# Two orders of TensorE work and one order of GpSimd work changed in a fused delta-net, attention and expert layer

## The edit

Three edits. In GpSimd's loop over units the fetch of unit u+4 and the scatter of unit u now stand ahead of the extra gate and down loads. On TensorE the row sum of tile 3 moves from the fourth step of item 10 to directly behind the row sum of tile 2, after item 9, and both stand behind the wait for 6 finished exponentials (3 for each tile) where the first waited for 3. And at the start of the delta stage the transposes of v no longer have half of the four side steps ahead of them.

```diff
@@ gpsimd, loop over units
             for u in range(UNITS):
-                load_extra(KIND_G, u + 4)
                 if u + 4 < UNITS:
                     fetch(u + 4)
+                spread(u)
+                load_extra(KIND_G, u + 4)
                 load_extra(KIND_D, u + 2)
-                spread(u)
                 load_extra(KIND_U, u + 4)
@@ tensor, loop over items
-                    if i == 10 and k == 3:
-                        pe.wait_ge(dec_done, 6)
-                        row_sums(3)
...
                 if i == 9:
-                    pe.wait_ge(dec_done, 3)
+                    pe.wait_ge(dec_done, 6)
                     row_sums(2)
+                    row_sums(3)
@@ tensor, start of the delta stage
             inv_turn(0)
-            side(PRE_STEPS[0] // 2)
             pe.wait_ge(ob_lo_done, TT)
             v_turn(0)
-            side(PRE_STEPS[0] - PRE_STEPS[0] // 2)
+            side(PRE_STEPS[0])
```

## The computation

```python
# branch A, the chunked gated delta rule (chunks of 64, 4 heads of 128)
G = jnp.cumsum(g, axis=-1)
decay = jnp.exp(jnp.where(causal, G[..., :, None] - G[..., None, :], -jnp.inf))
a_mat = jnp.where(strict, beta[..., :, None] * kk * decay, 0.0) + jnp.eye(CHUNK, dtype=f32)
sol = lax.linalg.triangular_solve(a_mat, rhs, left_side=True, lower=True, unit_diagonal=True)
# branch B, sliding-window attention over chunks: o_b
# feed-forward: top-1 of 4 groups, top-2 of its 4 experts, for each of 16 experts
act = jax.nn.silu(jnp.einsum('td,edf->tef', t, w_gate[e])) * jnp.einsum('td,edf->tef', t, w_up[e])
out = out + jnp.einsum('tef,efd->td', act * combine[:, e, None], w_down[e])
```

## The kernel as it stood

| what | value |
|---|---|
| median of 3 runs | 689.78 us (688.68 to 690.39) |
| profiled execution, its time / its span | 690.39 us / 688.7 us |
| TensorE matmul (PE) busy | 643.5 us, 93% |
| VectorE (DVE) busy | 472.4 us, 69% |
| ScalarE (ACT) busy | 396.5 us, 58% |
| GpSimd (POOL) busy | 168.7 us, 24% |
| chain that ended last, by engine | PE 89%, DVE 6%, DMA 2% |
| mean granted clock of TensorE | 0.965 |

### Profiler output for the unedited kernel

How to read it: one execution, slowest core, us unless ns; L and a number is a source line. 1 busy time by engine, 2 the same in 40 slices (tenths; PEclk the granted TensorE clock), 3 DMA queues, 4 the chain that set the end, 5 groups by cost and what they waited for, 6 DMA issues and landing times.

```text
span 688.7 us, 9262 instructions
## 1 busy us (share of the span) xinstructions
PE 643.5 (93%) x3376; PEld 538.8 (78%) x3376; DVE 472.4 (69%) x781; ACT 396.5 (58%) x673; POOL 168.7 (24%) x216
## 2 busy tenths in 40 slices
PE   5999999999999999999999998999999999999920
PEld 4688878788888888988888886788888888888810
DVE  4868995364621444424674657999999999999727
ACT  7428584255634332335352255288889898888623
POOL 7000007993000000000000001234644545445110
PEclk9999999999999999999999998699999999999975
DMA  8533335213222221111325805668687787876345
GB/s 270 167 101 80 62 79 149 64 61 77 65 63 63 62 62 61 62 62 62 122 64 202 345 32 197 193 194 277 211 284 259 232 289 240 305 251 218 106 157 227
DMA packets 73744, 104.63 MB, mean 152 GB/s; under 512 B 31649, under 2 KB 53218, under 8 KB 73570
## 3 DMA queue, kind: packets, MB, share of 16 engines
q1 hardware_dynamic: 60928, 95.57, 42.4%
q0 software_dynamic: 12672, 8.43, 4.0%
q10 hardware_dynamic: 98, 0.03, 0.0%
HBM read 123.90 MB, written 17.83 MB: 206 GB/s over the span
## 4 chain that ended last, share of the span: by engine, by line
PE 89%; DVE 6%; DMA 2%; ACT 1%; issue 1%; SPq 0%; POOLq 0%; DVEq 0%; ACTq 0%
PE bank L1628 24%; PE bank L1630 23%; PE bank L1629 23%; PE bank L2052 3%; PE bank L1780 2%; DMA expert_rows<-expert_rows_hbm 1%; PE bank L1686 1%; PE bank L1970 1%; PE bank L1799 1%; PE bank L1839 1%; PE bank L1849 1%; PE bank L1812 1%; PE bank L1635 1%; PE bank L2068 1%; DVE rank_onehot L1504 1%
## 5 line engine op out<-in xcount | busy, mean ns | idle before, releaser
L1628 PE MATMUL bank<-h_hi,w_hi 128*128 128x512 f32 x304 | 124.5, 410 | 1.6 <-DVE h_lo L1091 1.6
L1630 PE MATMUL bank<-h_hi,w_lo 128*128 128x512 f32 x304 | 119.6, 393 | 0.0
L1629 PE MATMUL bank<-h_lo,w_hi 128*128 128x512 f32 x304 | 119.4, 393 | 0.0
L1388 DVE TENSOR_TENSOR gate_up_lo<-ew_raw,gate_up_hi 128x1024 fp32r<-128x1024 f32 x92 | 108.4, 1220 | 5.2 <-ACT gate_up_hi L967 5.2
L703 POOL DMA_INDIRECT unit_tokens<-ffn_rows,row_index x23 | 29.7, 1292 | 277.9 <-DVE row_index L1512 266.2
L1069 DVE TENSOR_TENSOR w_lo<-w_raw,w_hi 128x2048 fp32r<-128x2048 f32 x26 | 59.7, 2296 | 48.6 <-ACT w_hi L758 48.5
L967 ACT ACTIVATE gate_up_hi<-ew_raw 128x1024 fp32r<-128x1024 f32 x92 | 91.9, 1052 | 0.7 <-DMA ew_raw<-in_w_up,extra_weight_rows 0.7
L1628 PE MATMUL bank<-gate_up_hi,unit_in_hi 128*128 128x512 f32 x184 | 76.9, 418 | 0.6 <-DVE unit_in_lo L1539 0.6
L1630 PE MATMUL bank<-gate_up_hi,unit_in_lo 128*128 128x512 f32 x184 | 73.1, 397 | 0.0
L1629 PE MATMUL bank<-gate_up_lo,unit_in_hi 128*128 128x512 f32 x184 | 72.9, 396 | 0.0
L1628 PEld LDWEIGHTS bank<-h_hi,w_hi 128*128 128x128 f32 x304 | 57.7, 190 | 13.6 <-issue 1.5
(11 more groups left out here) (364 smaller groups left out, 1291.9 us busy)
## 6 DMA issues: line engine op xcount, KB each, us to landing
w_raw<-in_w_in SPq DMA_DIRECT2D x16, 1024.0 KB, 5.2
ew_raw<-in_w_gate SPq DMA_DIRECT2D x32, 512.0 KB, 6.5
ew_raw<-in_w_up SPq DMA_DIRECT2D x32, 512.0 KB, 6.1
ew_raw<-in_w_down SPq DMA_DIRECT2D x32, 512.0 KB, 5.9
w_raw<-in_w_out SPq DMA_DIRECT2D x4, 1024.0 KB, 5.1
expert_rows<-expert_rows_hbm SPq DMA_DIRECT2D x8, 512.0 KB, 7.6
x_T<-in_x SPq DMA_DIRECT2D x4, 512.0 KB, 5.2
w_raw<-in_w_in SPq DMA_DIRECT2D x8, 256.0 KB, 4.3
```

The source lines that it names most:

```text
L1388: dve.tensor_tensor(dst, eraw[slot][:, :], hi.bitcast(F32), ALU.subtract).then_inc(elo_done, 1)
L1628: pe.matmul(out_ap, lhs_hi, rhs_hi, start=first, stop=False)
L1629: pe.matmul(out_ap, lhs_hi, rhs_lo, start=False, stop=False)
L1630: return pe.matmul(out_ap, lhs_lo, rhs_hi, start=False, stop=last)
```

## Timing with the edit

Change in run time: +0.97%.

The kernel with the change takes 696.04 us (median of 6 runs, 694.57 to 698.7) against 689.64 us before in the same comparison: ratio 1.0097, 95% interval 1.0067 to 1.0126, or 6.7 us slower. The prediction was 692.2 us with a range up to 694.4 us.

What follows compares the result with a forecast made beforehand. TensorE, busy 93% of the span and heading the chain of waits, was taken as the bound. 689.8 us plus 1.5 (row sums) plus 0.9 (transposes of v), with GpSimd at 0, gave 692.2 us, range 690.2 to 694.4.

Steps and rivals of the forecast that it cites:

- GpSimd's new order: GpSimd's loop over units: the extra gate load stands behind the scatter, which waits for the unit's output; counted as 0.
- the two TensorE terms: TensorE's row sums and transposes of v: new idle of 1.5 us and some 0.9 us.
- The wait of the row sums: TensorE after item 9: waiting for tile 1's last exponential, issue moves from 85.29 to about 86.8, 1.5 us new idle.
- that of the transposes of v: TensorE, delta stage: 1.2 us idle for the attention output's low part, 0.23 us waited later anyway, some 0.9 us left.
- The prediction's other outcome: TensorE: waits vanish in later slack or joining saves as much switching, 689.6 us; within 0.3% was given 0.40.
- the mechanism of the GpSimd edit, up to ScalarE: Extra units: the gate load behind the scatter lands after ScalarE wants it; ScalarE and VectorE slip by about 1 us.
- how late they are: Gate loads of an extra unit: land near 495 and 496.5, ScalarE wants them at 494.24; slip about 1 us.
- that TensorE absorbs the slip: TensorE in an extra unit: up-weights ready roughly 2 us early absorb the slip of about 1 us; cost 0.
- that one unit stands for all: Extra units: the GpSimd cost of 0 was argued from one unit, its output ready at 488.45.

## Afterwards

### Why the prediction was wrong

The direction was right, the size was not: 2.4 us were forecast and 6.7 us measured. The main cause of the slowdown is GpSimd's new order, which the prediction counted as 0. Alone it makes the kernel 3.9 us slower (ratio 1.0057, interval 1.0032 to 1.0081); the stretch from the first to the last down product grows from 200.1 to 203.7 us. The gathers of gate weights for the extra units now stand behind a scatter that waits for a unit's output, and so they come too late for ScalarE. With only the gate gathers put back ahead of the scatter the kernel takes 688.90 us against 688.95 before; with the scatter left ahead of them but taken from one unit earlier, so that it waits for nothing, 689.10 us. The two TensorE edits without GpSimd's order cost the rest: 3.0 and 2.3 us in two comparisons, 6.2 to 6.9 us with the 3.9.

**Right, by the traces: the two TensorE terms.** The wait of the row sums was put at 1.5 us and that of the transposes of v at 0.9 us net, 2.4 us together. Both edits without the GpSimd edit cost 3.0 and 2.3 us in two comparisons, and their stretch of the trace grew by 2.4 us in the one with an undisturbed clock. The new idles are 1.35 and 0.98 us. Alone, the row sums measured 0.0 us (-1.2 to 1.4) and the transposes 0.9 us (-0.1 to 1.9); the forecast 1.5 us lies at the edge of the first interval, so the timing doesn't confirm it, and only the trace shows 1.4 us. The prediction's other outcome, that later slack or the joining would pay the waits back, did not happen when both stood together.

**Right: the mechanism of the GpSimd edit, up to ScalarE.** The prediction saw that the gate gathers would land after ScalarE wants them. They do: ScalarE now waits for those of all 7 extra units, 7.1 us in all.

**Wrong: how late they are.** The prediction had the first half of the gate weights land near 495 and the second near 496.5, where ScalarE wants them at 494.24, and called the slip about 1 us. The waits are up to 2.04 us. Two things were missed. First, both halves of a gathered weight block count up one semaphore, and ScalarE starts on the first half only when both are in (its wait is for 32 where that of a plain load is for 16; the second half landed at 497.83 and ScalarE started at 497.92). So the late half is what counts, 2.3 us behind on the prediction's own numbers. Second, GpSimd did not issue as soon as the output was ready. The output was there at 489.99 and the scatter began at 490.79, when a split on VectorE had ended. The first gather, begun 0.18 us into VectorE's split of down weights, took 1.94 us; the next, begun 0.20 us ahead of the following split, took 1.00 us. The Trainium skill, GPSIMD Engine Reference, section Key points, says that GpSimd shares its SBUF interfaces with VectorE and contends with VectorE instructions that have two SBUF inputs. The split (raw weights minus high part, both in SBUF) is such an instruction, and 1.94 against 1.00 us fits this, though no run here took the split away.

**Wrong: that TensorE absorbs the slip.** This is the step that cost the forecast. The prediction compared the slip with the up weights, ready about 2 us ahead of need; in the kernel before they were (504.69 against 506.65). But the order on VectorE also puts the down weights and the low part of the hidden tile behind the gate split, and TensorE needs those sooner. In the kernel before, the hidden tile's low part ends at 502.42 and TensorE's down product begins at 503.12: 0.7 us of slack. After the change VectorE sat idle for 1.75 us ahead of the gate split, and TensorE waited 0.83 us in that unit.

**Wrong: that one unit stands for all.** The down gather of the last extra unit but one shares a turn of the loop with the gate gather of the last one. Behind the late scatter the down gather moved from 622.03 to 628.95 (2.7 us of it because the unit starts later), ScalarE waited 2.64 us for it, and TensorE 2.20 us. The unit that the prediction looked at doesn't show this. 0.83 and 2.20 us make up TensorE's 3.0 us of new waits in the units in the trace of the whole change, where the stretch of the units is 3.5 us longer.

What stays open: whether a fall of TensorE's granted clock behind the wait of the transposes makes a part of the wide spread of the times (694.57 to 698.7 us). It was in one trace of four with that wait, one of the two TensorE edits alone, where it cost 1.6 us, and isn't in the trace of the whole change. The clock varies elsewhere too: in the 40 us from 415 to 455, ahead of the units, its mean was 0.79 in the trace before and 0.87 in the one after.

### What to carry to other kernels

A queue that is served in order passes a wait on to all that stands behind it: before a store is put ahead of a load, ask when the store's own data is ready, and not how long it takes to issue. A store one step old in the same place cost nothing here, and the fresh one 3.9 us.

Slack must be read at every operand that a late one pushes, and in the turn of the loop where most loads meet. A slip of VectorE by 1.75 us had 2 us of room on the up weights and 0.7 us on the down path; the smaller one decided.

### What the hardware showed that was not expected

TensorE's granted clock can fall behind a short idle. It did so in one of the four traces that have the wait ahead of the transposes of v: after 0.59 and 0.98 us of idle among small transposes the mean clock was 0.68 for 3 us, matmuls started 0.43 us apart and not 0.23, and the stretch was 1.6 us longer than in a second trace of the same kernel. That spacing is the lower of its two levels, 1.2 and 2.4 GHz. That the idle brings the fall on is not shown.

The issue of an indirect gather or scatter on GpSimd has two usual lengths. In the units of the trace after, 57 took 0.99 to 1.05 us and 19 took 1.93 to 2.05 us; lying beside a subtraction of two SBUF tiles on VectorE is not enough for the long one. The issue at 492.12 began 0.18 us after the start of such a subtraction and took 1.94 us; the one at 494.36 began 0.20 us ahead of one and took 1.00 us.

```profile
491.94 2.36 DVE L1388 TENSOR_TENSOR down_lo<-ew_raw,down_hi 128x1024 fp32r<-128x1024 f32 x2
...
494.56 2.38 DVE L1388 TENSOR_TENSOR gate_up_lo<-ew_raw,gate_up_hi 128x1024 fp32r<-128x1024 f32 x2
```

Moving such an issue can change its own cost by 1 us.
